# The input's copy into the residual's DRAM buffer, issued in four steps behind four weight pairs

## The chip, the cores and the metric

The kernel runs on all 8 cores of one Trainium2 chip. Each core has its own 1,024 of the 8,192 positions (plus a halo of 32 before them), and no core waits for another. The time is the device's, in microseconds, of the slowest core.

## The reference

One layer of a streaming encoder on x (8192 positions x 2048 channels, f32):

```python
h = x
h = h + 0.5 * swiglu(rmsnorm(h, ffn1_norm), w_gate, w_up, w_down)     # D_FF = 5632
n = rmsnorm(h, mix_norm); z = n @ w_in                                # u, v, glu_a, glu_b, two gates
m = sigmoid(gate_a) * (spatial_gating(u, v) @ w_a) + sigmoid(gate_b) * (conv_module(glu_a, glu_b) @ w_b)
h = h + m @ w_out
h = h + 0.5 * swiglu(rmsnorm(h, ffn2_norm), ...)
h = h + sigmoid(rmsnorm(h, ple_norm) @ w_pg) * (p @ w_pp)
return rmsnorm(h, final_norm)
```

Only the beginning matters here: the first RMSNorm of x, the first SwiGLU, and the residual x to which half of the SwiGLU's result is added.

## The kernel before

Channels lie on the 128 partitions, positions along the free dimension. A core's 1,024 positions are two column blocks of 512, A and B, and a narrow block H for the halo and the blocks' edges (64 columns). Matmuls are bf16 and accumulate in f32.

**Weights.** Every weight tile is 1 MB in SBUF. It is loaded by GpSimd's queue (line 2058) into a ring of six places (five are in turn in the SwiGLU), in the order of use. GpSimd goes through that order by program: before it loads a tile it waits until TensorE has read the tile that held the place. So a load is issued when a product of TensorE frees a place, and all of GpSimd's other work (adds into DRAM, sums) stands in the same order.

**First SwiGLU.** Its 44 gate and up chunks are 22 weight tiles of gate and 22 of up, in three slices (tiles 0 to 7, 8 to 15, 16 to 21). Tiles 0, 1 and 2 are done plainly, for A, then H and B (line 529 is the matmul of the helper). From tile 3 on (`LEAD["f1"] = 3`) a gate and an up tile are a "pair" j, done by Strassen's scheme in `strassen` of `pe_prog`: seven products M, in the order 4, 3, 2, 5, 1, 6, 7, each for gate (g = 0) and up (g = 1), 8 matmuls each, so 112 in all (line 599). Between product 3 and product 2 of pair j stands the halo's product of pair j + 1 (64 small matmuls, line 529), which needs both raw tiles of pair j + 1; the halo's product of pair 3 stands ahead of pair 3. The first slice has the pairs 3 to 7. After product 5 a pair's two raw tiles are free, and GpSimd loads the next two tiles in their place. VectorE forms the sums of weights and inputs that the products need (for pair 3 also two sums of inputs, line 1304) and combines the products.

**The residual.** x is loaded into SBUF for the norm (lines 2069 and 2073), and that space is later taken by gate times up. The residual lives in a DRAM buffer `hsp` (8 MB) until the end of the first SwiGLU: x is copied into it from DRAM to DRAM, and the results of slices 1 and 2 are added to it by accumulating DMAs on GpSimd's queue (line 1957), each after a chunk of the down product. The first of these adds waits for all eight copies (`x_hsp[x]` at 64). SP reads the buffer back into SBUF at the start of the third slice.

**SP's queue** around the change: after the loads of x and two small constants (lines 2067 to 2075) it waits for the last normalized chunk of B, issues the eight copies (1 MB each, line 2101) without waits between them, and then waits for all adds of the first SwiGLU.

TensorE's progress is one semaphore, `mm_ok`; `at(mm_ok, event)` gives the count that an event reaches, and a product is the event `(s, "M", m, j, g)`:

```python
PRODUCTS = (4, 3, 2, 5, 1, 6, 7)
ins.then_inc(mm_ok, ev(mm_ok, use, [("w", t)] if m == 5 else ...))   # use = (s, "M", m, j, g)
```

Of the kernel before, what the change touches and what calls it, by code (L numbers as in the profile page):

```python
# [28 lines left out]
LEAD = {"f1": 3, "f2": 2}  # L29
# [9 lines left out]
class Marks:  # L39
# [11 lines left out]
    def ev(self, sem, event, frees=()):  # L51

        n = self.count.get(sem, 0) + 1
        self.count[sem] = n
        self.value[sem, event] = n
        for buf in frees:
            self.freed[buf] = (sem, n)
        return 1

    def at(self, sem, event):  # L60
        return self.value.get((sem, event), 1)
# [55 lines left out]
def pairs(s, i):  # L117

    return list(range(SLICES[i][0] // 2 + (0 if i else LEAD[s]), SLICES[i][1] // 2))
# [95 lines left out]
def build_nc():  # L215
# [33 lines left out]
    def sem(name):  # L249
        return st.enter_context(nc.semaphore(name))  # L250
# [96 lines left out]
    ev, at = marks.ev, marks.at  # L347
# [24 lines left out]
    mm_ok = sem("mm_ok")  # L372
# [1693 lines left out]
    def sp_prog(e):  # L2066
        e.dma_start(out=vecs[:, :, :], in_=vecs_d.rearrange("p (v k) -> p v k", k=NDC)).then_inc(vecs_ld, 16)
        for q in range(4):
            e.dma_start(out=hl[:, A, 4 * q:4 * q + 4, :], in_=xTv[:, 4 * q:4 * q + 4, 0:TN]).then_inc(x_ld[A][q], 16)
        e.dma_start(out=hh[:, :, :], in_=xhv).then_inc(xh_ld, 16)  # L2070
        e.wait_ge(w_ld[place[2]], 16)
        for q in range(4):
            e.dma_start(out=hl[:, B, 4 * q:4 * q + 4, :], in_=xTv[:, 4 * q:4 * q + 4, TN:T]).then_inc(x_ld[B][q], 16)
        e.dma_start(out=hmask[:, :], in_=hmask_d).then_inc(cst, 16)
        e.dma_start(out=dww[:, :, :], in_=dww_d.rearrange("p (c k) -> p c k", k=CW)).then_inc(cst, 16)

        def all_added(s):

            for n in (14, 15):
                for v in added[2 * (n % 2):2 * (n % 2) + 2]:  # L2080
                    e.wait_ge(v, 16 * at(v, (s, n)))

        def resident(s, to, js):

            def load(x, q, m):
                e.wait_ge(mm_ok, at(mm_ok, (s, "M", m, js[-1], 1)))
                e.dma_start(out=to[:, x, 4 * q:4 * q + 4, :], in_=hspv[:, x, 4 * q:4 * q + 4, :]).then_inc(h_ld[x][q], 16)

            e.dma_start(out=to[:, A, 0:4, :], in_=hspv[:, A, 0:4, :]).then_inc(h_ld[A][0], 16)
            load(B, 0, 2)  # L2090
            load(A, 1, 5)
            load(B, 1, 1)
            load(A, 2, 4)
            load(A, 3, 3)
            load(B, 2, 6)
            load(B, 3, 7)

        e.wait_ge(xn_ok, at(xn_ok, ("f1", B, NDC - 1)))
        for q in range(4):
            for x in (A, B):  # L2100
                e.dma_start(out=hspv[:, x, 4 * q:4 * q + 4, :],
                            in_=xTv[:, 4 * q:4 * q + 4, x * TN:x * TN + TN]).then_inc(x_hsp[x], 16)
        all_added("f1")
        e.dma_start(out=bsB, in_=bsB_d.rearrange("p (g i) -> p g i", i=128)).then_inc(cst, 16)
        resident("f1", h, pairs("f1", 2))
        for x, q in ((A, 0), (B, 0), (A, 1), (A, 2), (A, 3), (B, 1), (B, 2), (B, 3)):
            e.wait_ge(h_ok, at(h_ok, ("f1", 2, x, 4 * q + 3)))
            e.wait_ge(hh_ok, at(hh_ok, ("f1", 2, 2 * q + 1)))
            e.dma_start(out=hspv[:, x, 4 * q:4 * q + 4, :], in_=h[:, x, 4 * q:4 * q + 4, :]).then_inc(h_sp[x][q], 16)
        for q in range(4):  # L2110
            e.wait_ge(h_sp[A][q], 16)
            e.wait_ge(h_sp[B][q], 16)

        def back(x, q):
            e.dma_start(out=h[:, x, 4 * q:4 * q + 4, :], in_=hspv[:, x, 4 * q:4 * q + 4, :]).then_inc(h_ld[x][q], 16)

        e.wait_ge(mm_ok, at(mm_ok, (1, "mixp", 0, NDC - 1)))
        back(B, 0)
        back(B, 1)
        e.wait_ge(yb_ok, at(yb_ok, (1, NDC - 1)))  # L2120
        for q in range(4):
            back(A, q)
        e.wait_ge(m_ok, at(m_ok, (1, 2, 3)))
        back(B, 2)
        e.wait_ge(m_ok, at(m_ok, (1, 2, 7)))
        back(B, 3)
        for x, q in ((A, 0), (B, 0), (A, 1), (A, 2), (A, 3), (B, 1), (B, 2), (B, 3)):
            e.wait_ge(h_ok, at(h_ok, ("wo", x, 4 * q + 3)))
            e.dma_start(out=hspv[:, x, 4 * q:4 * q + 4, :], in_=h[:, x, 4 * q:4 * q + 4, :]).then_inc(h_sp[x][q], 16)
        for q in range(4):  # L2130
            e.wait_ge(h_sp[A][q], 32)
            e.wait_ge(h_sp[B][q], 32)
        all_added("f2")
        resident("f2", hl, pairs("f2", 2))
        for x, lo, hi in ((A, 0, TN), (B, 0, 256), (B, 256, TN)):
            for dc in range(NDC):
                use = ("out", x, dc, lo)
                i = ots.where.get(use, 0)
                e.wait_ge(o_ok, at(o_ok, use))
                e.dma_start(out=oTv[:, dc, x * TN + lo:x * TN + hi], in_=outs[:, i, 0:hi - lo]).then_inc(  # L2140
                    o_out[i], 16 * ev(o_out[i], use, [("out", use)]))
        for i in range(8):
            e.wait_ge(o_out[i], 96)

    def z_view(p, c):

        return zs[p][:, c if c < 15 else PE_CONV[0], :]

    progs = (pe_prog, act_prog, dve_prog, pool_prog, sp_prog)
    rings = (banks, tmps, tmphs, sqs, ots, wsums)  # L2150
    for _ in range(2):
# [6 lines left out]
    with nc.Block() as block:  # L2158
        @block.tensor
        def _(e):  # L2160
            pe_prog(e)

        @block.scalar
        def _(e):
            act_prog(e)

        @block.vector
        def _(e):
            dve_prog(e)

        @block.gpsimd
        def _(e):
            pool_prog(e)

        @block.sync
        def _(e):
            sp_prog(e)
# [62 lines left out]
```

## Time and profile before

| | |
|---|---|
| median of three runs | 2982.98 us (2977.72 to 3314.76) |
| profiled execution | 2970.04 us |
| its span, slowest core (core 0) | 2968.5 us |
| spans of the eight cores | 2959.5 to 2968.5 us |
| TensorE busy | 2896.5 us, 98% |
| VectorE busy | 1836.9 us, 62% |
| DMA | 396.19 MB, mean 133 GB/s |

The profile is of one execution, and times in it count from the start of the core's span. "PE" is TensorE's matmuls, "PEld" its weight loads, "DVE" VectorE, "ACT" ScalarE, "POOL" GpSimd, "SPq" SP's queue. Matmul ends are modelled, and a few matmul records can be missing. "DMA share" is the mean busy share of the core's 16 DMA engines.

### The profile page before, as it was taken

Reading aid. Unit: us, or ns where it says so; the run is one execution under the profiler, and the core shown is the slowest. Engines: PE = TensorE matmul, PEld = TensorE weight load, DVE = VectorE, ACT = ScalarE, POOL = GpSimd, SP = SyncE. Lnnn points to the kernel's source line nnn. Section 1 sums busy time; section 2 is a strip of 40 time slices with the busy share of each in tenths; the row PEclk is TensorE's granted clock in tenths of the full one; section 3 lists DMA queues with packets and bytes.
Section 4 is the critical chain, followed back from the end, with each engine's and each line's share of the span. In section 5 each row is a group of like instructions: output and inputs, shape, how many; then the busy total and the mean of one; then the engine's idle time right before and its main releaser. Section 6 shows DMA issues by size and latency. Waiting matters only on the chain.

```text
span 2968.5 us, 49012 instructions; the slowest of 8 cores (2959.5 to 2968.5 us)
## 1 busy us (share of the span) xinstructions
PE 2896.5 (98%) x17753; PEld 1380.7 (47%) x17753; DVE 1836.9 (62%) x2823; ACT 521.2 (18%) x909; POOL 418.8 (14%) x517
## 2 busy tenths in 40 slices
PE   5999999999999999999999999999999999999997
PEld 2444555455554444444444444444444444444445
DVE  2467566756647877741688852246775677665467
ACT  2111111111112121030012021121111111111233
POOL 0000100010022041110023110130001000100420
PEclk9999999999999999999999999999999999999998
DMA  8764964498378677888868889964449645965633
GB/s 198 126 130 95 162 113 86 86 156 150 75 210 165 121 135 137 152 148 154 148 119 150 150 151 209 181 162 88 92 90 158 123 86 102 161 122 131 134 69 114
DMA packets 74090, 396.19 MB, mean 133 GB/s; under 512 B 9472, under 2 KB 13824, under 8 KB 34816
## 3 DMA queue, kind: packets, MB, share of 16 engines
q0 software_dynamic: 50096, 324.82, 62.4%
q1 hardware_dynamic: 23760, 68.24, 7.3%
q8 instruction: 148, 2.42, 0.3%
q14 instruction: 86, 0.70, 0.1%
HBM read 625.55 MB, written 67.11 MB: 233 GB/s over the span
## 4 chain that ended last, share of the span: by engine, by line
PE 91%; DVE 3%; DMA 3%; issue 2%; ACT 0%; POOL 0%; SPq 0%; DVEq 0%; POOLq 0%; ACTq 0%
PE ps L529 35%; PE ps L599 30%; PE ps L654 12%; PE ps L789 7%; PE ps L720 4%; DMA ring<-f1u 1%; PE ps L758 1%; DMA low<-xT 1%; DMA ring<-f1g 1%; DVE h L1260 1%; DVE low L1260 1%; DVE h L1876 0%; PE ps L837 0%; DVE rs L1255 0%; DVE rs L1881 0%
## 5 line engine op out<-in xcount | busy, mean ns | idle before, releaser
L529 PE MATMUL ps<-low,ring 128*128 128x512 bf16 (+1 forms) x4032 | 764.9, 349 | 2.8 <-DVE low L1743 2.8
L529 PEld LDWEIGHTS ps<-low,ring 128*128 128x128 bf16 x4032 | 347.6, 98 | 396.5 <-issue 16.7
L599 PE MATMUL ps<-low,ring 128*128 128x512 bf16 x1920 | 418.2, 379 | 0.0
L599 PE MATMUL ps<-h,ring 128*128 128x496 bf16 x1824 | 390.2, 374 | 0.0
L1718 DVE SCALAR_TENSOR_TENSOR h<-low,dww_sb,h 128x512 f32<-128x512 bf16 x480 | 361.4, 818 | 0.0
L599 PEld LDWEIGHTS ps<-low,ring 128*128 128x128 bf16 x1920 | 187.9, 98 | 226.5
L599 PEld LDWEIGHTS ps<-h,ring 128*128 128x128 bf16 x1824 | 177.7, 98 | 200.5 <-issue 3.1
L529 PE MATMUL ps<-h,ring 128*128 128x496 bf16 (+2 forms) x1024 | 204.7, 356 | 14.6 <-DMA ring<-f1g 8.2
L1528 DVE SCALAR_TENSOR_TENSOR tmp<-ps,tmp 128x496 f32<-128x496 f32 (+1 forms) x128 | 84.2, 679 | 126.5 <-PE ps L654 125.0
L1968 POOL TENSOR_TENSOR rs<-rs,sq 128x512 f32<-128x512 f32 x105 | 126.3, 1203 | 198.8 <-ACT sq L950 195.3
L529 PEld LDWEIGHTS ps<-h,ring 128*128 128x128 bf16 x1024 | 101.2, 99 | 110.4 <-issue 22.7
L654 PE MATMUL ps<-h,ring 128*128 128x512 bf16 x640 | 141.1, 379 | 0.7 <-DVE tmp L1528 0.7
L654 PE MATMUL ps<-low,ring 128*128 128x496 bf16 x640 | 139.1, 372 | 0.0
L2058 POOL DMA_DIRECT2D ring<-win x96 | 52.0, 543 | 540.6 <-PE ps L529 380.1
L1415 DVE TENSOR_TENSOR tmp<-tmp,ps 128x512 f32<-128x512 f32 (+1 forms) x78 | 52.9, 680 | 112.6 <-PE ps L599 112.6
L1793 DVE TENSOR_TENSOR tmp<-tmp,ps 128x512 f32<-128x512 f32 x32 | 22.0, 688 | 160.6 <-PE ps L789 160.6
L529 PE MATMUL ps<-ring,low 128*128 128x512 bf16 x512 | 113.6, 379 | 0.0
L789 PE MATMUL ps<-h,ring 128*128 128x512 bf16 x512 | 113.1, 379 | 0.0
L789 PE MATMUL ps<-low,ring 128*128 128x512 bf16 x512 | 112.8, 379 | 0.0
L654 PEld LDWEIGHTS ps<-h,ring 128*128 128x128 bf16 x640 | 62.4, 98 | 76.8 <-issue 2.0
L1158 ACT ACTIVATE tmp<-ps 128x512 f32<-128x512 f32 x64 | 37.8, 597 | 325.9 <-PE ps L529 325.8
L654 PEld LDWEIGHTS ps<-low,ring 128*128 128x128 bf16 x640 | 61.5, 98 | 67.7
(195 smaller groups left out, 3179.9 us busy)
## 6 DMA issues: line engine op xcount, KB each, us to landing
ring<-win POOLq DMA_DIRECT2D x96, 1024.0 KB, 9.3
ring<-f1g POOLq DMA_DIRECT2D x22, 1024.0 KB, 13.3
ring<-f1u POOLq DMA_DIRECT2D x22, 1024.0 KB, 10.4
ring<-f2g POOLq DMA_DIRECT2D x22, 1024.0 KB, 12.0
ring<-f2u POOLq DMA_DIRECT2D x22, 1024.0 KB, 8.6
ring<-f1d POOLq DMA_DIRECT2D x16, 1024.0 KB, 10.5
hsp<-h POOLq DMA_DIRECT2D x32, 512.0 KB, 15.2
hsp<-low POOLq DMA_DIRECT2D x32, 512.0 KB, 13.8
```

Of the source, the lines that this page charges most:

```text
L529: ins = e.matmul(out, lhs(k), rhs(k), start=(first and k == 0), stop=(k == nk - 1), skip_group_check=True)
L599: ins = e.matmul(ps[:, b, lo:], w[:, k, :], xo[:, k, lo:], start=(k == 0 and m in (4, 3, 1, 6)), stop=(k == 7), skip_group_check=True)
L654: ins = e.matmul(ps[:, b, lo:], w[:, k, :], go[:, k, lo:], start=(k == 0 and m in (2, 5, 1, 7)), stop=(k == 7), skip_group_check=True)
L720: ins = e.matmul(ps[:, b, lo:], wt[:, k, l * 128:(l + 1) * 128], gbuf[:, k, x, lo:], start=(k == 0), stop=(k == nk - 1), skip_group_check= ...
L789: ins = e.matmul(ps[:, b, :], wt[:, k, l * 128:(l + 1) * 128], src[:, k, :], start=(k == 0), stop=(k == NDC - 1), skip_group_check=True)
L1158: e.activation(tmp[:, i, :], ps[:, banks.where[use], :], AF.Sigmoid).then_inc(gate_ok, ev(gate_ok, use, [("bank", use)]))
L1260: e.scalar_tensor_tensor(xr(s, x, dc), hs[s][:, x, dc, :], vecs[:, vi, dc:dc + 1], rs[:, x, :], ALU.mult, ALU.mult).then_inc(xn_ok, ev(xn_ ...
L1415: e.tensor_tensor(tP[g][:, lo:], tP[g][:, lo:], ps[:, 2 + g, lo:], ALU.add).then_inc(st_ok, ev(st_ok, (s, j, "r", g)))
L1528: return e.scalar_tensor_tensor(out[:, lo:], ps[:, bank, lo:], 0.5, other[:, lo:], ALU.mult, op)
L1718: ins = e.scalar_tensor_tensor(R1[:, c, :], z[:, 2 + k:2 + k + TN], dww[:, c, k:k + 1], R1[:, c, :], ALU.mult, ALU.add)
L1968: e.tensor_tensor(rs[:, x, :], rs[:, x, :], sq[:, sqs.where.get((s, x, dc), 0), :], ALU.add).then_inc(sum_ok, ev(sum_ok, (s, x, dc), [("sq ...
L2058: e.dma_start(out=ring[:, place[t], 0:nk_of(t) * 256], in_=wd[name][j]).then_inc(w_ld[place[t]], 16)
```

## The change

Ahead of the q-th step's two copies (one of A, one of B, 1 MB each) SP waits until TensorE has finished product 1 of the up half of pair 3 + q. The wait for the last normalized chunk of B stays ahead of the first.

```diff
         e.wait_ge(xn_ok, at(xn_ok, ("f1", B, NDC - 1)))
         for q in range(4):
+            e.wait_ge(mm_ok, at(mm_ok, ("f1", "M", 1, LEAD["f1"] + q, 1)))
             for x in (A, B):
                 e.dma_start(out=hspv[:, x, 4 * q:4 * q + 4, :],
                             in_=xTv[:, 4 * q:4 * q + 4, x * TN:x * TN + TN]).then_inc(x_hsp[x], 16)
```

## Rows read from the trace of the kernel before

**Rows 1.** The page: engines' busy time, and the chain that ended last by engine.

```profile
PE 2896.5 (98%) x17753; PEld 1380.7 (47%) x17753; DVE 1836.9 (62%) x2823; ACT 521.2 (18%) x909; POOL 418.8 (14%) x517
...
PE 91%; DVE 3%; DMA 3%; issue 2%; ACT 0%; POOL 0%; SPq 0%; DVEq 0%; POOLq 0%; ACTq 0%
```

**Rows 2.** Waits of TensorE, 90 to 400 us: total, times, longest.

```profile
PE ps L529 <- DMA ring<-f1u: 10.9, 3, 6.0
PE ps L529 <- DVE h L1260: 0.3, 1, 0.3
```

**Rows 3.** Timeline: start, length, instruction, [idle before it <- releaser].

```profile
140.29 3.57 PE L529 MATMUL ps<-xnh,ring 128*128 128x64 bf16 x64 [3.75 <-DMA ring<-f1u]
143.67 8.00 PE L599 MATMUL ps<-h,ring 128*128 128x496 bf16 x32
157.63 3.57 PE L529 MATMUL ps<-xnh,ring 128*128 128x64 bf16 x64 [5.96 <-DMA ring<-f1u]
161.01 11.21 PE L599 MATMUL ps<-h,ring 128*128 128x496 bf16 x48
...
166.88 4.62 DVE L1304 TENSOR_TENSOR h<-h 128x2048 bf16<-128x2048 bf16 x4
...
175.40 10.20 PE L599 MATMUL ps<-h,ring 128*128 128x496 bf16 x48
...
186.79 2.03 PE L529 MATMUL ps<-xnh,ring 128*128 128x64 bf16 x64 [1.18 <-DMA ring<-f1u]
...
212.08 2.03 PE L529 MATMUL ps<-xnh,ring 128*128 128x64 bf16 x64
```

**Rows 4.** Windows: length, engines' busy us, granted clock (PEclk), DMA share, GB/s.

```profile
93.00:106.00 13.00, 12.71 (x116) 6.93 (x116) 3.89 (x7) 1.17 (x2) 0.00 (x0) 1.00 0.62 110
106.00:122.00 16.00, 16.00 (x135) 8.45 (x132) 7.54 (x10) 1.73 (x4) 0.69 (x2) 1.00 0.93 159
122.00:137.00 15.00, 14.54 (x125) 7.75 (x123) 2.00 (x4) 1.45 (x3) 0.90 (x2) 1.00 0.98 173
137.00:158.00 21.00, 11.75 (x104) 7.13 (x105) 8.40 (x15) 1.45 (x3) 1.06 (x2) 0.80 0.98 162
158.00:168.00 10.00, 10.00 (x89) 6.11 (x87) 3.53 (x6) 1.45 (x3) 0.26 (x1) 0.75 0.93 150
168.00:187.00 19.00, 17.82 (x93) 8.22 (x91) 16.13 (x26) 2.40 (x4) 0.81 (x2) 1.00 0.98 193
187.00:212.00 25.00, 25.00 (x175) 12.61 (x171) 15.38 (x26) 3.85 (x7) 1.06 (x2) 1.00 0.53 113
212.00:237.00 25.00, 25.00 (x177) 12.68 (x175) 18.97 (x33) 3.85 (x7) 1.06 (x2) 1.00 0.44 85
...
192.00:194.00 2.00, 2.00 (x11) 0.98 (x10) 1.66 (x3) 0.07 (x1) 0.00 (x0) 1.00 0.00 0
```

**Rows 5.** Timeline of TensorE on core 1 (first two), then on core 4.

```profile
134.83 2.03 PE L529 MATMUL ps<-xnh,ring 128*128 128x64 bf16 x64 [2.94 <-DMA ring<-f1u]
152.74 3.57 PE L529 MATMUL ps<-xnh,ring 128*128 128x64 bf16 x64 [9.19 <-DMA ring<-f1u]
...
136.30 2.03 PE L529 MATMUL ps<-xnh,ring 128*128 128x64 bf16 x64 [3.09 <-DMA ring<-f1u]
154.84 3.57 PE L529 MATMUL ps<-xnh,ring 128*128 128x64 bf16 x64 [9.81 <-DMA ring<-f1u]
```

**Rows 6.** DMAs into hsp: all before 800 us; first two copies; last two.

```profile
L2101 SPq DMA_DIRECT2D hsp<-xT x8: 627/1813/22572, 93.7 to 144.7; - x8
DMA to landing us min/median/max: 9.3/13.7/71.7
...
DMA to landing us min/median/max: 13.0/15.7/18.3
...
DMA to landing us min/median/max: 46.6/52.8/59.1
```

**Rows 7.** Loads issued at 64.3, 64.9, 121.8, 137.1, 167.8, 194.4, 196.1, 219.7: us to landing.

```profile
ring<-f1g POOLq DMA_DIRECT2D x1, 1024.0 KB, 10.5
ring<-f1u POOLq DMA_DIRECT2D x1, 1024.0 KB, 14.9
...
ring<-f1u POOLq DMA_DIRECT2D x1, 1024.0 KB, 18.3
...
ring<-f1u POOLq DMA_DIRECT2D x1, 1024.0 KB, 20.4
...
ring<-f1u POOLq DMA_DIRECT2D x1, 1024.0 KB, 18.8
...
ring<-f1u POOLq DMA_DIRECT2D x1, 1024.0 KB, 9.1
ring<-f1g POOLq DMA_DIRECT2D x1, 1024.0 KB, 13.2
```

**Rows 8.** Timeline of GpSimd's and SP's queues.

```profile
137.09 0.53 POOL L2058 DMA_DIRECT2D ring<-f1u  x1 [14.19 <-PE ps L529]
194.38 0.53 POOL L2058 DMA_DIRECT2D ring<-f1u  x1 [24.43 <-PE ps L599]
196.05 0.53 POOL L2058 DMA_DIRECT2D ring<-f1g  x1 [1.14 <-PE ps L599]
293.08 0.90 POOL L1957 DMA_DIRECT2D hsp<-h  x1 [2.21 <-DVE h L1528]
...
701.71 0.33 SPq L2104 DMA_DIRECT2D low<-bsB  x1
```

**Rows 9.** Chain of waits in order of time: start, length, what.

```profile
186.79 2.03 PE ps L529 x64
188.81 23.43 PE ps L599 x112
212.24 1.87 PE ps L529 x64
```

## Prediction, made before the changed kernel ran

> **What bounds the kernel now.** I read the spans of all cores first, then the page, then the windows of the first 240 us, and last the waits, the timeline and the landings inside them. TensorE is busy for 98% of the span and holds 91% of the chain that ended last [rows 1], so only what stops or slows TensorE counts. On the slowest core nearly all its stops between 90 and 400 us are three waits of the small halo products (line 529) for an "up" weight tile, 10.9 us together [rows 2]. They are at 140.29, 157.63 and 186.79 [rows 3]. The reader is to see that the first two halo passes also took 3.57 us each, where the third took 2.03 for the same 64 matmuls, and that the granted clock of 137 to 168 us was 0.80 and 0.75, against 1.00 around it [rows 4]: after stops of 3.75 and 5.96 us TensorE ran for a while at the lower of its levels (1.2 of 2.4 GHz, mixed with the higher in those windows). Cores 1 and 4 show the same pair of waits [rows 5], 12.1 and 12.9 us, so all cores pay about alike.
>
> Why is the tile late? The eight input copies are issued from 93.69 us on, and the last of them lands near 191 us (144.7 + 46.6) [rows 6]; in just that stretch the DMA share is 0.93 to 0.98, and it falls to 0.00 at 192 [rows 4]. Weight loads issued inside it take 18.3 to 20.4 us (the up tiles of pairs 3, 4 and 5); the same kind of load issued at 194 or 219 takes 9.1, with the gate tile behind it at 13.2 [rows 7].
>
> **The change part by part.** Nothing is computed or moved that was not before; four waits are added on SP's queue and eight copies start later. The waits themselves cost SP some hundredths of a us each, and behind them SP has nothing until 701.71 us [rows 8], so no engine is delayed by SP's standing still. The four steps are not bunched: each waits for product 1 of pair 3, 4, 5 or 6, and pairs are 25.3 us apart (1.87 of halo and 23.43 of products) [rows 9].
>
> *Removed.* The three waits, 3.75 + 5.96 + 1.18 = 10.9. The slow clock: two halo passes, 2 x (3.57 - 2.03) = 3.1; 32 products in 8.00 where 112 take 23.43, so 6.69, gives 1.3; 48 products in 11.21 where a later group takes 10.20, gives 1.0 [rows 3, 9]. Together 16.3 us.
>
> *A new, shorter wait for pair 4's up tile.* GpSimd issues it at 137.09, when its ring place comes free behind a product of TensorE at 136.5, and that doesn't change [rows 8]. TensorE now passes the halo of pair 3 at once (136.54 to 138.57, its tile issued at 121.84 lands by some 132), does 32 products (6.69) and wants pair 4's tile at 145.3. No row shows this pair of loads, 0.5 us apart, without copies beside it. The nearest are the two issued at 64.33 and 64.86, 10.5 for the first and 14.9 for the second; from below 9.1 [rows 7]. I take 10.5, since the up tile is the first of its pair: it lands at 147.6, a wait of 2.3 us; bounds 0.9 (9.1) and 6.7 (14.9). I charge no slow clock for 2.3 us: cores 1 and 4 waited 2.94 and 3.09 and their halo pass was still 2.03 [rows 5]. At 6.7 it would cost up to 1.5 + 1.0 again.
>
> *VectorE in pair 3* has its extra input sums (line 1304, 4.62 us) between the second and the fifth product. It released the seventh product at 175.40, 14.4 us after M2's start at 161.01; at full clock TensorE wants it 4 x 3.35 = 13.4 after. Part of the offset is the slow product before it, which goes too: I take 0, at most 1.0 [rows 3].
>
> *Added: contention inside the pairs.* A step issues 2 MB of copies behind product 1. In the pair with the loads at 194.38 and 196.05, M2, M5 and M1 are 48 of the 112 products from 188.81 on: product 1 ends at 188.8 + 48 x 0.209 = 198.9, so a copy starts 4.5 us behind the up tile's issue [rows 8, 9]. That tile is then 4.5 of 9.1 = 49% done. The rest at the pace of a load beside copies (18.3 to 20.4 for a whole one) is 9.3 to 10.4: it lands 13.8 to 14.9 after its issue. It is wanted by the next halo at 212.08, 17.7 after [rows 3, 8]. So 0 us, with 2.8 to spare. The cover is gone when a step's copies still run as the next up tile is issued. DMA time: the seven windows from 93 to 212 us hold 0.62x13 + 0.93x16 + 0.98x15 + 0.98x21 + 0.93x10 + 0.98x19 + 0.53x25 = 99 us of all engines, a quiet pair 0.44 x 25 = 11.0 for two loads [rows 4]; less nine loads at 5.5 the copies took 50, 6.2 each. A pair with a step needs 11.0 + 12.4 = 23.4 of its 25.3 us. It fits narrowly. From above: an up tile that meets copies all the way, 20.4 - 17.7 = 2.7 us, for the tiles of pairs 5, 6 and 7, 8.1 in all.
>
> *The end of the copies.* GpSimd's first add into the buffer (at 293.08; it waits for all eight) will come at some 279. The product 1 that ends at 198.9 is pair 4's; pair 6's comes two pairs on, at 249.5, and 14 earlier once the waits are gone, so the fourth step starts at about 235. The first two copies, before any load was beside them, landed within 13.0 and 18.3 us [rows 6, 8]: over 40 us early. Cost 0.
>
> **Sum:** -16.3 + 2.3 = -14.0 us. Directly: pair 5's halo, at 186.79 now, comes at 147.6 + 1.9 + 80 x 0.209 + 6.7 = 172.9, which is 13.9 earlier. TensorE has no slack later that would swallow it, and all cores have the same gain. The profiled execution is 2970.04 (span 2968.5), 12.9 under the median of the runs, 2982.98, so this gives 2956 for such an execution and **2969 on the median's scale**.
>
> **Rivals.** *Late by a step's copies, each pair:* the narrow fit fails and the up tiles of pairs 5 to 7 are 2.7 late each; gain 14.0 - 8.1 = 5.9, time 2977. For it: 23.4 of 25.3 us full; against it: 2.8 us of margin. *Nothing is gained:* the loads are slow at that place for another cause than the core's own copies (the other cores' traffic, say): 2983. Against it: the share falls and the landing halves just when the copies end [rows 4, 7]. *Slower:* the copies' completion. Copies queued behind others took 46.6 and 59.1 us, and the longest 71.7 [rows 6]. If the last lands later than 43 us after 235, GpSimd stands at the first add, with the down weights queued behind it on its queue. That decides from where the stall passes the loads' slack and the gain: at 71.7 us of landing (the longest of any DMA into that buffer before 800 us) 28.6 of stall, less some 9 of slack (a load takes 9.1 where 17.7 are free), less 14, is 6 slower: 2989. Against it: only two copies are in flight at a time.
>
> The rule that speaks for this rival is in the Trainium skill, DMA: Bandwidth & Descriptors, Rules for kernel authors: issue a DMA early and wait on its semaphore late, so that its cost overlaps with compute. By it the copies are best where they are, and moving them 70 to 140 us later can only shorten their cover. The trace agrees that the early copies are long done when the buffer is first added to, and shows beside it what they cost the loads; no run here shows a copy issued late.
>
> **How the numbers follow.** Forecast (gain 10 to 16) 0.75; late at each step 0.14; nothing gained 0.05; slower 0.04; anything else 0.02. Own range of the forecast: 14.0 +2.3 -0.9 = 15.4 of gain at best, 16.3 - 6.7 - 2.5 = 7 with the slowest pair-4 load, so 2967 to 2976 on the median's scale; executions of the same kernel lie apart by 2970, 2978 and 2983, as much as the gain, so I open it to 2954 at the low end and to 2984, where the rival without gain stands. 2% is 60 us, about what a measurement of this kernel can tell from no change, and no case reaches it: within 2% 0.97, faster 0.01, slower 0.02.
>
> **What would show it.** Right: copies in four bursts of two, near 158, 184, 209 and 235 us; DMA share under 0.6 from 106 to 137; no halo wait for pair 3; one of 1 to 3 us near 147; clock 1.00 from 137 to 168; up tiles landing 13 to 15 us after issue; the windows from 187 on filled to over 0.9. Wrong: halo waits near 173, 198 or 223 (the steps collide with the tiles), a wait of over 4 us near 147, or GpSimd waiting at line 1957 for more than the 2.2 us that it waits there now.

## The result, and the profile after

The changed kernel took 2961.2 us against 2980.35 for the kernel before (medians of four runs each). The ratio of the two is 0.9944, 95% interval 0.9923 to 0.9965, a gain of 10 to 23 us with 17 in the middle; run again on another occasion it gave 0.9939 (0.9921 to 0.9957). The forecast was a gain of 14 and a time of 2969, in a range of 2954 to 2984. A few executions in which one die ran at a lower clock are left out of every ratio here and below.

Timeline of TensorE in the changed kernel: the only halo wait of core 0, and what follows it; then that of core 5, the slowest core of this execution.

```profile
138.38 6.86 PE L599 MATMUL ps<-h,ring 128*128 128x496 bf16 x32
147.28 2.03 PE L529 MATMUL ps<-xnh,ring 128*128 128x64 bf16 x64 [2.04 <-DMA ring<-f1u]
149.15 10.20 PE L599 MATMUL ps<-h,ring 128*128 128x496 bf16 x48
...
162.53 10.20 PE L599 MATMUL ps<-h,ring 128*128 128x496 bf16 x48
172.57 2.03 PE L529 MATMUL ps<-xnh,ring 128*128 128x64 bf16 x64
...
149.90 2.94 PE L529 MATMUL ps<-xnh,ring 128*128 128x64 bf16 x64 [3.08 <-DMA ring<-f1u]
152.66 10.91 PE L599 MATMUL ps<-h,ring 128*128 128x496 bf16 x48
```

Beside [rows 3] the waits for pair 3 and pair 5 are gone, the one for pair 4 is 2.04 instead of 5.96 us, and the halo pass of pair 5 starts at 172.57 instead of 186.79, which is 14.2 us earlier. On the eight cores the remaining wait is 0.45 to 3.08 us. Core 5 has the longest, and there the halo pass took 2.94 us and the next 48 products 10.91 instead of 10.20: a little of the low clock is left on that core (granted clock 0.92 from 137 to 158 us).

Windows of core 0 in the changed kernel (columns as in [rows 4]):

```profile
106.00:122.00 16.00, 16.00 (x138) 8.53 (x135) 7.53 (x10) 1.72 (x4) 0.56 (x2) 1.00 0.36 67
122.00:137.00 15.00, 15.00 (x143) 8.22 (x141) 2.94 (x6) 1.39 (x3) 1.03 (x2) 1.00 0.79 141
137.00:158.00 21.00, 18.96 (x193) 10.49 (x189) 13.76 (x22) 2.95 (x7) 2.11 (x4) 1.00 0.63 108
158.00:168.00 10.00, 10.00 (x50) 4.60 (x49) 9.90 (x17) 1.41 (x3) 0.00 (x0) 1.00 1.01 129
187.00:212.00 25.00, 25.00 (x176) 12.72 (x175) 17.30 (x30) 3.85 (x7) 1.06 (x2) 1.00 0.95 164
212.00:237.00 25.00, 25.00 (x177) 12.68 (x175) 18.87 (x32) 3.86 (x7) 1.06 (x2) 1.00 0.96 167
```

The granted clock is 1.00 where it was 0.80 and 0.75, and the pairs from 187 on, half empty of DMA before (0.53, 0.44), are filled to 0.95. TensorE is busy all of 25 us in them: the copies are hidden.

DMA issues of the changed kernel on core 0, issued near 137, 155, 180 and 205 us (size, median us to landing; of the last three windows the up tile and the load behind it), and the landings of all eight copies (minimum, median, maximum):

```profile
ring<-f1u POOLq DMA_DIRECT2D x1, 1024.0 KB, 9.9
...
ring<-f1u POOLq DMA_DIRECT2D x1, 1024.0 KB, 11.4
ring<-f1g POOLq DMA_DIRECT2D x1, 1024.0 KB, 18.3
...
ring<-f1u POOLq DMA_DIRECT2D x1, 1024.0 KB, 10.2
ring<-f1g POOLq DMA_DIRECT2D x1, 1024.0 KB, 20.1
...
ring<-f1u POOLq DMA_DIRECT2D x1, 1024.0 KB, 11.3
ring<-f1d POOLq DMA_DIRECT2D x1, 1024.0 KB, 19.3
...
DMA to landing us min/median/max: 18.6/21.5/25.6
```

The up tiles take 10.2 to 11.4 us where 17.7 are free; the load behind each, which is wanted a pair later, takes the delay (18 to 20 instead of 13.2 in [rows 7]). GpSimd's queue of core 0 in the changed kernel:

```profile
137.23 0.53 POOL L2058 DMA_DIRECT2D ring<-f1u  x1 [14.20 <-PE ps L529]
...
278.88 0.89 POOL L1957 DMA_DIRECT2D hsp<-h  x1 [2.22 <-DVE h L1528]
```

From the issue of pair 4's up tile to the first add it was 293.08 - 137.09 = 156.0 us [rows 8] and is 141.7: 14.3 gained. The same measure from one up tile earlier (from the issue of pair 3's, at 121.84 before and 121.97 after on core 0, to the first add) can be taken on every core. It is, for the cores 0 to 7, 171.2, 169.4, 171.0, 169.9, 169.7, 171.0, 168.8, 169.8 us before and 156.9, 155.6, 157.3, 155.4, 155.3, 159.6, 155.3, 156.8 after. The gain is 13.6 us on the mean (170.1 to 156.5) and 11.5 on core 5, which kept 3.08 us of waiting. The repeated run has a mean of 156.8. This stretch resolves differences of about a microsecond, which the ratios don't, and is used below.

### The profile page after: what moved, and what is told of

Same layout as the page of the kernel before. It is cut to its first block, busy times and chain, and to the rows that moved or that the text cites. A ratio compares the mean times of both kernels' runs of the same rounds, so it can differ in the third digit from the quotient of the medians.

```text
span 2959.4 us, 49016 instructions; the slowest of 8 cores (2944.9 to 2959.4 us)
## 1 busy us (share of the span) xinstructions
PE 2891.5 (98%) x17753; PEld 1377.6 (47%) x17753; DVE 1836.3 (62%) x2823; ACT 521.2 (18%) x909; POOL 417.9 (14%) x517
## 4 chain that ended last, share of the span: by engine, by line
PE 90%; DMA 4%; DVE 3%; issue 2%; ACT 0%; POOL 0%; SPq 0%; DVEq 0%; POOLq 0%; ACTq 0%
PE ps L529 35%; PE ps L599 31%; PE ps L654 11%; PE ps L789 7%; PE ps L720 4%; DMA hsp<-low 1%; PE ps L758 1%; DMA low<-xT 1%; DMA ring<-f1u 1%; DMA ring<-f1g 1%; DVE low L1260 1%; DVE h L1260 0%; DVE h L1876 0%; PE ps L837 0%; DVE rs L1881 0%
## 5 line engine op out<-in xcount | busy, mean ns | idle before, releaser
L529 PEld LDWEIGHTS ps<-low,ring 128*128 128x128 bf16 x4032 | 347.3, 98 | 395.6 <-issue 14.9
## 6 DMA issues: line engine op xcount, KB each, us to landing
ring<-win POOLq DMA_DIRECT2D x96, 1024.0 KB, 10.5
ring<-f1g POOLq DMA_DIRECT2D x22, 1024.0 KB, 13.4
ring<-f1u POOLq DMA_DIRECT2D x22, 1024.0 KB, 10.2
```

The source lines that it names most:

```text
L529: ins = e.matmul(out, lhs(k), rhs(k), start=(first and k == 0), stop=(k == nk - 1), skip_group_check=True)
```

## The experiments

Each is the changed kernel with one edit, where nothing else is said. The diffs of the first, second and fourth are written against the kernel before, the others against the changed kernel. "The stretch" is that from the issue of pair 3's up tile to the first add, as the mean of the eight cores in the profiled execution: 170.1 us before, 156.5 and 156.8 in the two runs of the changed kernel.

**No copies at all.** What do the four steps still cost, and is the wait that is left theirs?

```diff
-        for q in range(4):
...
-                            in_=xTv[:, 4 * q:4 * q + 4, x * TN:x * TN + TN]).then_inc(x_hsp[x], 16)
...
-                if n == 0 and s == "f1":
-                    e.wait_ge(x_hsp[x], 64)
...
+                how = {} if s == "f1" and i == 0 else {"accum_op": ALU.add}
...
-                            accum_op=ALU.add).then_inc(v, 16 * ev(v, (s, n)))
+                            **how).then_inc(v, 16 * ev(v, (s, n)))
```

> Leaves the input out of the residual: no copies at all, and the first slice's eight pairs of results are written into the buffer rather than added. Theory (the steps are hidden whole, and the remaining wait of 2 us at pair 4's halo is not the copies' doing): the wait at pair 4's halo stays at 0.5 to 3 us by core, up tiles land in 9 to 11 us, and the time is that of the changed kernel within 2 us. Rival (the steps still cost in the pairs, by loads or by something on VectorE or TensorE): 4 to 8 us faster than the changed kernel.

Measured: 0.9953 of the kernel before (0.9938 to 0.9967), beside 0.9944 and 0.9939 for the changed kernel in its two comparisons. The wait at pair 4's halo is 0.24 to 2.40 us by core, as with the copies (0.45 to 3.08). The ratios alone, each good to 4 or 6 us, could hide a few microseconds; the stretch settles it, 156.3 us without copies beside 156.5 and 156.8 with them. Leaving the copies out gains nothing on having them in steps: they are hidden whole, and the remaining wait is that of a load issued 8.0 us ahead of its use (at 137.23, wanted at 145.2).

**All eight copies at once, but late.** Is it the place or the steps?

```diff
+            e.wait_ge(mm_ok, at(mm_ok, ("f1", "M", 1, LEAD["f1"], 1)))
```

> All eight copies behind product 1 of pair 3, one wait, no steps. Theory (a weight load that meets queued copies takes 18 to 20 us instead of 9 to 15, and costs only what exceeds its slack): the halo of pair 3 waits for nothing and the halo of pair 4 some 2 us, as in the changed kernel. Copies run from 159 to about 255. The up tiles issued near 180 and 205 then take 18.3 to 20.4 us where 17.7 are free: 0.6 to 2.7 us of waiting each, 1 to 5 in all, so 1 to 5 us above the changed kernel and 10 to 14 below the one before. Rival (that the copies come in steps is what brings the gain, a queue of eight does the same harm anywhere): waits of 4 to 9 us at two halos again and the slow clock behind them, time within 4 us of the kernel before.

Measured: 0.9989 (0.9978 to 1.0001), on the same occasion as the 0.9953 without copies (the changed kernel wasn't run then): nearly the whole gain is gone. Timeline of TensorE on core 1, then core 0, of this kernel:

```profile
141.40 2.03 PE L529 MATMUL ps<-xnh,ring 128*128 128x64 bf16 x64 [0.85 <-DMA ring<-f1u]
195.27 3.32 PE L529 MATMUL ps<-xnh,ring 128*128 128x64 bf16 x64 [3.06 <-DMA ring<-f1u]
228.04 3.57 PE L529 MATMUL ps<-xnh,ring 128*128 128x64 bf16 x64 [5.75 <-DMA ring<-f1u]
...
198.96 2.03 PE L529 MATMUL ps<-xnh,ring 128*128 128x64 bf16 x64 [0.51 <-DMA ring<-f1u]
200.82 4.56 PE L599 MATMUL ps<-h,ring 128*128 128x496 bf16 x21
211.20 8.23 PE L599 MATMUL ps<-h,ring 128*128 128x496 bf16 x27 [5.83 <-issue]
234.38 2.03 PE L529 MATMUL ps<-xnh,ring 128*128 128x64 bf16 x64 [1.56 <-DMA ring<-f1u]
```

Pair 3 and 4 are as in the changed kernel, but the up tiles of pairs 6 and 7 (wanted at the halos near 199 and 234 on core 0) are late again, by up to 3.6 and 6.5 us by core, with slow halo passes behind them (3.32, 3.57). Up tiles took 18.1 and 20.9 us on core 0. Some cores also stop for up to 5.8 us with no releaser shown (below). I had expected waits of 0.6 to 2.7 and only 1 to 5 us lost; the measured result lies at the rival's number. The stretch is 165.4 us: of the 13.6 gained, 4.7 are left. So the steps are the larger part of the change: a backlog of eight copies did most of its harm at the later place too.

The same kernel in a further run, beside the last experiment:

> The kernel of one wait ahead of all eight copies again, beside the one with 40 more instructions, on the same chip. Both theories: the stop without a releaser is again on most cores 27 matmuls before the group's end, 0.3 to 6 us; halo waits of 0.5 to 7 us at pairs 6 and 7.

Its halos of pairs 6 and 7 waited up to 4.97 and 4.65 us (one core not at all at pair 6), its stretch was 166.8 us; the stop without a releaser was there on two cores only, 1.94 and 0.99 us.

**Copies issued together with the up tile.** Is it the head start?

```diff
-            e.wait_ge(mm_ok, at(mm_ok, ("f1", "M", 1, LEAD["f1"] + q, 1)))
+            e.wait_ge(mm_ok, at(mm_ok, ("f1", "M", 5, LEAD["f1"] + q, 0)))
```

> Each step waits for the gate half of product 5 instead of the up half of product 1, so a step's copies are issued at the same moment as the up tile, 4.5 us earlier in the pair. By the prediction's working (a load beside copies goes at half its pace, and only the 4.5 us of head start save it) the up tiles of pairs 5, 6 and 7 land 18.3 to 20.4 us after their issue, and their halos wait 0.6 to 2.7 us each: 2 to 8 us above the changed kernel. Rival (a load that is first in its own queue keeps most of its pace beside two copies, as the 10.2 to 11.4 us in the changed kernel suggest): they land in 11 to 15 us, no halo of pairs 5 to 7 waits, and the time is the changed kernel's.

Its profiled execution took 2959.1 us; there is no ratio for it, so the trace is what can be read. Landings of the three up tiles on core 0, issued at 155.17, 180.47 and 207.27:

```profile
ring<-f1u POOLq DMA_DIRECT2D x1, 1024.0 KB, 15.6
...
ring<-f1u POOLq DMA_DIRECT2D x1, 1024.0 KB, 19.0
...
ring<-f1u POOLq DMA_DIRECT2D x1, 1024.0 KB, 17.9
```

The head start is worth 4 to 9 us of landing (10.2 to 11.4 with it). But 17.7 us are free, so it costs 1.35 and 0.33 us of halo waits on core 0, 2.3 us in all on the worst core and nothing on cores 1, 2 and 5. Landings lie between the two theories, the waits at the low end of the first. The stretch is 157.7 us, 1 us more than in the changed kernel.

**First step where it was.** Does any early copy hurt?

```diff
+            if q:
+                e.wait_ge(mm_ok, at(mm_ok, ("f1", "M", 1, LEAD["f1"] + q, 1)))
```

> The first step's two copies stay where they were before the change (near 93 us, no added wait); the other three steps as in the changed kernel. Theory (what hurt was the backlog of eight copies that the loads of pairs 3 to 5 had to pass; two copies are done by 112, and only the gate load of pair 3, issued near 106, meets their end): no wait at pair 3's halo, pair 4's as in the changed kernel, time within 3 us of it. Rival (any copy ahead of pair 3 delays the loads of pairs 3 and 4): a wait of 1 to 4 us at pair 3's halo, or 1 to 3 us more at pair 4's.

The changed kernel on the same chip:

> The changed kernel again, as the measure for the three others on the same chip. Theory: 0.993 to 0.997 of the kernel before; one halo wait of 0.2 to 3.1 us per core, at pair 4. Rival (the gain was one chip's): 0.998 or more.

Measured: 0.9943 (0.9924 to 0.9962) beside 0.9939: the same. No core waits at pair 3's halo; at pair 4's they wait 0.46 to 4.05 us, mean 2.1, beside 0.73 to 2.50, mean 1.5. The stretch is 157.5 us, 0.7 to 1.0 more. Two copies that are nearly done before the loads come are almost as good as hidden ones; the last microsecond is perhaps theirs.

**Twice the copies in each step.** Where is the cover gone?

```diff
...
+            for x in (A, B):
+                e.dma_start(out=dupv[:, x, 4 * q:4 * q + 4, :],
+                            in_=xTv[:, 4 * q:4 * q + 4, x * TN:x * TN + TN]).then_inc(x_dup, 16)
+        e.wait_ge(x_dup, 128)
```

> Each step issues two further copies of the input into a second buffer that nobody reads: 4 MB a pair instead of 2. Theory (a pair of 25.3 us holds 11.0 us of loads and 12.4 of copies; with 24.8 of copies it is overfull by 10, so copies pile up from step to step): up tiles of pairs 6 and 7 land in 15 to 20 us and their halos wait 0 to 3 us each; the fourth step's own two copies, issued at 235 behind some 30 us of backlog, land near 300, after the first add at 279; GpSimd stands there some 20 to 35 us and TensorE loses 10 to 30: 2970 to 3000 us, and about 10 to 40 above the changed kernel. Rival (copies only fill time that the loads leave, so doubling them costs nothing): within 3 us of the changed kernel, no stop at the first add.

Measured: 1.0102 (1.0078 to 1.0125), 3008.6 and 3012.4 us: slower than before by 23 to 37 us, and 49 above the changed kernel where 10 to 40 were expected. Waits of TensorE from 100 to 450 us on core 0, and GpSimd's row at the first add (the added lines shift 1957 to 1960):

```profile
PE ps L657 <- ACT tmp L1028: 31.1, 2, 30.9
PE ps L532 <- DMA ring<-f1u: 6.5, 3, 3.3
PE ps L602 <- issue: 0.9, 1, 0.9
...
312.22 0.89 POOL L1960 DMA_DIRECT2D hsp<-h  x1 [28.40 <-DMA hsp<-xT]
```

Both costs come together: late up tiles in the pairs (6.5 us) and, far larger, copies that aren't there at the first add (28.4 us of GpSimd, 30.9 of TensorE). By core the second stop is 25 to 45 us of GpSimd and 27 to 43 of TensorE. I had allowed 35 and 30, and had left out the low clock that follows (granted clock 0.56 from 315 to 345 us on core 0). A pair holds the loads and 2 MB of copies, not 4.

**All eight copies behind the last pair.** What does lateness cost by itself?

```diff
-            e.wait_ge(mm_ok, at(mm_ok, ("f1", "M", 1, LEAD["f1"] + q, 1)))
+            e.wait_ge(mm_ok, at(mm_ok, ("f1", "M", 1, SLICES[0][1] // 2 - 1, 1)))
```

> All eight copies behind product 1 of pair 7, the last of the slice, at about 260 us. Theory (lateness costs only where the first add into the buffer, at 279, finds copies missing, since the down weights are queued behind it on GpSimd): eight copies alone take some 9 us each, so they end near 335; GpSimd stands at the first add for some 50 us, TensorE runs out of down weights and loses 35 to 50 us: about 3000 us, slower than before by 15 to 30. Rival (the adds can wait without hurting the loads): within 5 us of the changed kernel.

Measured: 2999.7 us in the profiled execution (the kernel before had a median of 2972.4 on that occasion). GpSimd's row, TensorE's, and the chain of waits (start, length, what) on core 0:

```profile
327.42 0.89 POOL L1957 DMA_DIRECT2D hsp<-h  x1 [50.52 <-DMA hsp<-xT]
...
338.84 5.24 PE L654 MATMUL ps<-low,ring 128*128 128x496 bf16 x16 [41.06 <-ACT tmp L1025]
...
304.88 24.66 DMA hsp<-xT
...
330.19 7.69 DMA hsp<-h
...
337.97 0.04 ACT h L1051
...
338.11 0.59 ACT tmp L1025
...
338.84 11.93 PE ps L654 x48
```

Time and size are as expected, the path is not. TensorE does not run out of down weights: it waits for ScalarE's copy out of a bank (line 1025), which stands on ScalarE's queue behind a piece (line 1051) that needs the window in SBUF, and the window is free only when the add that reads it has landed. The add stands behind the copies. By core GpSimd stands for 39 to 51 us and TensorE for 33 to 43.

**The halo of pair 4 one product later.** Can the last 2 us go too? In pair 3 only it stands behind product 2.

```diff
-                if m == 3 and after is not None:
+                if m == (2 if j == LEAD[s] else 3) and after is not None:
```

> In pair 3 alone the halo product of pair 4 stands behind product 2 instead of behind product 3, so pair 4's up tile is wanted 3.35 us later. Theory (the wait left at pair 4's halo is only that its place comes free 8.7 us before it is wanted): that wait goes on cores where it was under 3.3 us; VectorE's combining of pair 3 starts about as late as it does now, so part comes back as a wait at product 6 or 7 of pair 3 or none: 0 to 2 us faster than the changed kernel. Rival (VectorE and ScalarE are held by the later halo): a stop of 1 to 4 us at product 7 of pair 3, and no gain or a loss of up to 2 us.

Measured: 0.9937 (0.9914 to 0.9959), beside 0.9939. TensorE on core 0:

```profile
149.93 2.03 PE L529 MATMUL ps<-xnh,ring 128*128 128x64 bf16 x64
...
163.17 10.20 PE L599 MATMUL ps<-h,ring 128*128 128x496 bf16 x48 [1.18 <-DVE tmp L1449]
```

The wait for the tile is gone on all eight cores, and on all eight product 7 now waits 1.17 to 1.26 us for VectorE, which begins the sums that it waits for (line 1449) 22.3 us after pair 3's first product, where it was 23.1. A mean wait of 1.5 us became one of 1.2 and the stretch 156.4: both theories had a share, and the time doesn't show it.

**Forty more instructions ahead of pair 3**, on the kernel with all copies at once:

```diff
+            if s == "f1" and j == LEAD[s]:
+                for _ in range(40):
+                    e.wait_ge(mm_ok, at(mm_ok, ("f1", "h", 0)))
```

> The eight copies at once behind pair 3's product 1, and 40 waits that have long been met put into TensorE's own queue ahead of pair 3, so that everything behind stands 40 instructions further down its program. With eight copies at once TensorE stopped for 0.3 to 5.8 us on five of eight cores with nothing shown as releaser, always 27 matmuls before the end of the group behind pair 5's first halo product. Theory (it stops for its own next block of instructions, which a DMA brings and which waits in the queue with the copies): the stop is again there on several cores, but some 20 matmuls earlier, as the block's border has moved by 40 instructions and a matmul is two of them. Rival (the stop belongs to a product or to its data): it stays 27 matmuls before the group's end, or is gone.

The stop without a releaser behind pair 6's halo was gone on all eight cores; none came 20 matmuls earlier, and the 40 waits cost 3.9 us themselves. Since its twin without the 40 showed the stop on two cores only, this doesn't separate the theories. It is left open.

## Why the prediction was right, and where it missed

- **The cause.** Right. The copies' backlog made the tiles late: without it the waits of pairs 3 and 5 are gone, with it moved they come back at pairs 6 and 7 (all eight at once). The rival without gain named the other cores' traffic as an example. Every run moves the copies of all cores together, so none separates a core's own copies from its neighbours'; the packets of the core's own engines (below) speak for its own.
- **The sum.** -14.0 was forecast for core 0; the trace has 14.2 to pair 5's halo and 14.3 to the first add, 13.6 on the mean of the cores. It lies inside the measured gain of 10 to 23. The stated range of times doesn't tell the cases apart, since 2954 to 2984 also holds the rivals at 2977 and 2983; the interval of the ratio excludes both (5.9 and 0 of gain), and the traces show the path.
- **The new wait.** 2.3 us from a landing of 10.5; measured 2.04 from 9.9 on core 0. Right there; by core it is 0.45 to 3.08.
- **The slow clock.** Charging none for 2.3 us held on core 0, but not as a rule: on core 5 a stop of 3.08 us was followed by a halo pass of 2.94, and in the repeated run one core stopped for 2.04 and its pass took 3.37, while others passed in 2.03 after 2.41 and 2.50. Part of such a pass ran at the lower level, 1.2 instead of 2.4 GHz (granted clock 0.86 from 148 to 160 us on that core of the repeated run), and it costs about 1 to 2 us there. In all traces of this case 42 halo passes of the pairs 3 to 7 follow a stop of 2.0 to 3.1 us, and 17 of them took 2.4 to 3.6 us. Core 6 of the kernel before was one (2.78, then 2.41); the prediction looked at two cores that were not. That core 0 escaped is in part luck.
- **VectorE in pair 3.** Taken as 0; product 7 starts 162.53 - 149.15 = 13.4 us after product 2, with no idle. Right. It was as narrow as said: shifting the halo by one product opened 1.2 us.
- **The step that was mis-sized:** "The rest at the pace of a load beside copies (18.3 to 20.4 for a whole one) is 9.3 to 10.4: it lands 13.8 to 14.9 after its issue." It landed after 10.2 to 11.4. The packets of core 0's two queues in stretches of 3 us show what happened (q0 carries the weight loads, q1 the copies; packets, MB, share of 16 engines). In order: the changed kernel from 161 and from 173 us, the kernel before from 137 and from 170, and the kernel with the copies issued together with the up tile from 158.

```profile
q0 software_dynamic: 44, 0.36, 98.7%
...
q1 hardware_dynamic: 484, 0.96, 83.2%
q0 software_dynamic: 29, 0.11, 17.2%
...
q0 software_dynamic: 57, 0.40, 90.4%
q1 hardware_dynamic: 55, 0.11, 12.6%
...
q1 hardware_dynamic: 345, 0.69, 87.8%
q0 software_dynamic: 1, 0.01, 1.4%
...
q1 hardware_dynamic: 241, 0.49, 71.0%
q0 software_dynamic: 15, 0.12, 36.0%
```

  The step's copies are issued at 159.44, and none of their packets moves before 165; the up tile, issued at 154.88, has landed by 166.3. Then the queues take turns (28 packets to 32 from 167 to 170), which the gate tile behind pays for, and from 173 on the copies have the engines. So the up tile did not share the engines for the second half of its way, but only for its last microsecond: the queue that was first kept them. It is the same the other way round. Pair 5's up tile of the kernel before is issued at 167.75 beside running copies, and from 170 to 173 a single load packet moves beside 345 of the copies. With copies and tile issued together, 15 move beside 241. Part of such a late start is there in any case: the load issued at 194.38, with nothing beside it, moved its first packets after 196.

  Where both queues are in flight (137 to 140 before) they take turns, 57 packets to 55, but a load's are about 7 KB and a copy's 2 KB, so the load keeps 0.40 of 0.51 MB. By the Trainium skill, DMA: Bandwidth & Descriptors, Queues, rings and completion order, an engine takes turns between queues packet by packet. The 57 to 55 agree; the 44 to none and the 345 to 1 do not, and here the measurement decides. Why the second queue starts so late is not shown.

  The 18 to 20 us of before are thus those of loads that came to running copies. Some stood behind a late load besides: the gate tile issued 0.5 us after pair 3's up tile took 26.8 us, until 149.2, with pair 4's up tile behind it. Pair 5's up tile had no load ahead of it (the gate tile issued at 137.61 took 29.6 us and was there at 167.2) and took 18.8 all the same. Both rows are of the kernel before.

```profile
ring<-f1g POOLq DMA_DIRECT2D x1, 1024.0 KB, 26.8
...
ring<-f1g POOLq DMA_DIRECT2D x1, 1024.0 KB, 29.6
```

- **DMA shares.** From 187 on over 0.9, as said (0.95, 0.96). "Under 0.6 from 106 to 137" held narrowly for the whole stretch (0.57), but not for its second half: 0.36, then 0.79, since two loads at 122 fill their stretch alone.
- **The end of the copies.** "Over 40 us early" was a slip: 44 us lay between the last step's start and the first add, of which the landing takes its part. The last copy was issued at 235.9 and took at most 25.6, so it was there by 261.5, 17 us ahead of the add at 278.88.
- **The slower rival.** Its price came out (all copies late: 41 us of TensorE for 50.5 of GpSimd, where a slack of some 9 was allowed), but its path was wrong: the windows of the down product, not the weights behind the add. The 9 us were worked out from the weights, so that they fit is luck; by core the difference is 5 to 10. The rule of the Trainium skill that spoke for it (DMA: Bandwidth & Descriptors, Rules for kernel authors: issue early, wait late) turned out the other way here: eight copies issued early cost 14 to 18 us, since they share engines with loads that are wanted sooner, and issued 65 us or more later in steps they cost nothing. With all eight behind the last pair it came true: TensorE stood for 41 us.
- **The rival of late steps** (2.7 us each) did not happen in the changed kernel, but is what all eight at once and the doubled steps show, and in small (1.35 and 0.33 us on core 0) the steps issued together with the tile.

## What to carry to other kernels

A transfer with a far deadline should not be queued whole ahead of loads with near ones: cut it into steps that fill the idle share of each period (here 12 us of engine time into 25.3 us pairs that held 11), issue each step a little after the urgent load of its period, which then has the engines first, and leave the last one its landing time before the first use. In this kernel moving it without cutting brought almost nothing (0.9989 against 0.9944). Before expecting more, leave the transfer out once: that bound was reached here.

## What the runs showed that I had not expected

- Eight copies in one queue are worse than their engine time: halo waits of up to 6.5 us at pair 7, when the same load stream with 2 MB steps had none. An up tile there took 20.9 us.
- In pair 5 TensorE stopped with no releaser shown ("issue") for 0.2 to 5.8 us, always with 27 matmuls left of the 48 behind pair 6's first halo product (they are products 2, 5 and 1 of pair 5). It did so only in kernels whose copies run in that stretch: with doubled steps on all eight cores (0.2 to 4.2 us), with all eight at once on five (0.3 to 5.8), and on one or two cores each of the repeated run (1.02), of the copies issued together with the tile (1.44), of the first step left in place (0.47, 0.21) and of the later halo (1.29, 1.57). The kernels without copies in that stretch have none there (the one before, the one without copies, the one with all eight behind the last pair). On core 0 of the kernel with all copies at once, a 16 KB packet of the instruction queue falls into the stop, at 208 to 209 us, and TensorE goes on at 211.20:

```profile
q8 instruction: 1, 0.02, 11.6%
```

  Such a packet moves at that place without a stop too (core 0 of the changed kernel, 199 to 200 us). That TensorE's next instructions came late behind the copies fits, and is not shown: the experiment meant to move the stop made it vanish.
- Two copies of 1 MB from DRAM to DRAM, with no load beside them but with further copies queued behind, took 13.0 and 18.3 us [rows 6], where a pair of weight loads lands in 9 to 15 [rows 7].
